# A diffusion block on eight cores: modulation chunks, turns and weight blocks of the first two tiles in another order

## The diff under test

SyncE issues the second tile's first half after eight chunks instead of four, and the second halves of both tiles after twelve instead of eight. TensorE takes three chunks of group 1 right behind the first turn; from then on the four blocks that a group opens are run as: one block of tile 0, the remaining chunks of the next group, the other block of tile 0, the next turn, and then both blocks of tile 1. Before, the turn came between the two blocks of tile 1 (in group 2's pass, between the tiles). VectorE's split of the second tile's first half moves to behind the second `mod_copy`, and its splits of the second halves are spread over two groups. The order on ScalarE and the amount of work stay as they are.

```diff
@@ -537,9 +537,9 @@
 
             first_half(0)
             for c in range(N_FIRST):
-                if c == MOD_CHUNKS:
+                if c == 2 * MOD_CHUNKS:
                     first_half(1)
-                if c == 2 * MOD_CHUNKS:
+                if c == 3 * MOD_CHUNKS:
                     second_half(0)
                     second_half(1)
                 if c >= FIRST_RING:
@@ -777,38 +777,40 @@
             pe.wait_ge(consts_done, 1)
             for k in range(KB):
                 norm_stat(0, k)
-            def first_mods(q):
-                for c in range(MOD_CHUNKS * q, MOD_CHUNKS * q + MOD_CHUNKS):
+            def first_mods(chunks):
+
+                for c in chunks:
                     mod_step(c)
 
-            def first_tile(n, q, between=None):
-
-                if q < 2:
+            def first_block(n, k):
+
+                if k < 4:
                     pe.wait_ge(first_w_hi, n + 1)
                     pe.wait_ge(first_w_lo, n + 1)
                 else:
                     split_ready(n)
+                pe.wait_ge(h_lo_ready, k + 1)
+                for m in range(2):
+                    c = slice(P * m, P * m + P)
+                    three(ps[:, n, m, :], w_hi[:, n, k, c], w_lo[:, n, k, c], h_hi[:, k, :], h_lo[:, k, :], k == 0, k == KB - 1,
+                          tile_done if k == KB - 1 and m == 1 else None)
+
+            pe.wait_ge(csil_done, 2)
+            first_mods(range(4))
+            mod_turn(0)
+            first_mods(range(4, 7))
+            for q in range(FIRST_GROUPS):
+                c = MOD_CHUNKS * (q + 1)
+                if q in (1, 2):
+                    first_mods(range(c, c + 2))
+                first_block(0, 2 * q)
+                if q < FIRST_GROUPS - 1:
+                    first_mods(range(c + (2 if q else 3), c + 4))
+                first_block(0, 2 * q + 1)
+                if q < FIRST_GROUPS - 1:
+                    mod_turn(q + 1)
                 for k in (2 * q, 2 * q + 1):
-                    pe.wait_ge(h_lo_ready, k + 1)
-                    for m in range(2):
-                        c = slice(P * m, P * m + P)
-                        three(ps[:, n, m, :], w_hi[:, n, k, c], w_lo[:, n, k, c], h_hi[:, k, :], h_lo[:, k, :], k == 0, k == KB - 1,
-                              tile_done if k == KB - 1 and m == 1 else None)
-                    if k % 2 == 0 and between is not None:
-                        between()
-
-            pe.wait_ge(csil_done, 2)
-            first_mods(0)
-            mod_turn(0)
-            for q in range(2):
-                first_tile(0, q)
-                first_mods(q + 1)
-                first_tile(1, q, lambda: mod_turn(q + 1))
-            first_tile(0, 2, lambda: first_mods(3))
-            mod_turn(3)
-            first_tile(1, 2)
-            for n in range(2):
-                first_tile(n, 3)
+                    first_block(1, k)
 
             def conv_taps(j):
 
@@ -1733,6 +1735,8 @@
             for q in range(FIRST_GROUPS):
                 dve.wait_ge(mod_read, MOD_CHUNKS * (q + 1))
                 nc.vector.tensor_copy(mod_copy[:, :], at_ps[:, 3, 0:TILE_W]).then_inc(mod_copied, 1)
+                if q == 1:
+                    first_lo(1)
                 dve.wait_ge(mod_summed, q + 1)
                 nc.vector.tensor_copy(set_cols(mods, q, 1), set_ps(1)).then_inc(mods_ready, 1)
                 dve.wait_ge(mods_ready, q + 1)
@@ -1743,11 +1747,8 @@
                 if q == 0:
                     root_there(0)
                 norm(0, range(2 * q, 2 * q + 2))
-                if q == 0:
-                    first_lo(1)
-                elif q == 1:
-                    second_lo(0, 0)
-                    second_lo(1, 1)
+                if q in (1, 2):
+                    second_lo(q - 1, q - 1)
 
             def convolve(j, t0, t1):
 
```

## What the kernel has to compute

```python
for i in range(DEPTH):
    ...
    sh, sc, gt = jnp.split((s_lat @ w_mod[i] + b_mod[i])[:, None, :], 3, axis=-1)
    h = _rms(x, norm_g[i]) * (1.0 + sc) + sh
    ...
def _conv_mixer(h, w_in, dw, db, ln_g, ln_b, w_out):
    a, b, g = jnp.split(h @ w_in, 3, axis=-1)
    y = a * jax.nn.sigmoid(b)
    ...
```

## The kernel as it stood

| | |
|---|---|
| time, median of 3 runs (lowest to highest) | 879.43 us (878.13 to 880.15) |
| the profiled execution's own time | 878.18 us |
| span of its slowest core (all cores) | 876.2 us (866.8 to 876.2) |
| busy: TensorE matmul / VectorE / ScalarE | 809.5 us (92%) / 476.2 us (54%) / 253.1 us (29%) |
| chain that ended last: TensorE / DMA / VectorE / ScalarE | 69% / 14% / 9% / 4% |
| HBM traffic | 208 GB/s over the span |

### Profiler output for the unedited kernel

The page is one execution under the profiler, slowest core; times in us unless marked ns, Lnnn a source line. Parts: engine busy times, 40 slices in busy tenths (PEclk is TensorE's granted clock), DMA queues, the critical chain, the costliest instruction groups (busy, mean ns, idle before and its releaser), DMA issues.

```text
span 876.2 us, 11552 instructions; the slowest of 8 cores (866.8 to 876.2 us)
## 1 busy us (share of the span) xinstructions
PE 809.5 (92%) x4886; PEld 602.8 (69%) x4886; DVE 476.2 (54%) x673; ACT 253.1 (29%) x381; POOL 43.5 (5%) x87
## 2 busy tenths in 40 slices
PE   4799999999999999999999899999999999987665
PEld 1566565665667888787898679888877876654333
DVE  1549999998886788946669253533343202120001
ACT  4224312310383363423434132332230023021001
POOL 0001010100000100010000010000000000000000
PEclk9899999999999999999999999999999999989998
DMA  9967464634215616484482789774546749999994
GB/s 241 320 216 233 153 178 158 192 102 155 79 49 164 221 49 192 152 266 159 132 253 87 258 279 301 237 255 147 193 150 230 214 163 313 341 349 342 324 341 174
DMA packets 33315, 183.15 MB, mean 209 GB/s; under 512 B 3696, under 2 KB 3952, under 8 KB 18032
## 3 DMA queue, kind: packets, MB, share of 16 engines
q1 hardware_dynamic: 21312, 139.15, 49.1%
q0 software_dynamic: 11520, 41.95, 15.4%
q10 hardware_dynamic: 432, 1.31, 0.4%
HBM read 182.13 MB, written 0.26 MB: 208 GB/s over the span
## 4 chain that ended last, share of the span: by engine, by line
PE 69%; DMA 14%; DVE 9%; ACT 4%; issue 2%; SPq 1%; DVEq 0%; ACTq 0%
PE ps L587 14%; PE ps L589 13%; PE ps L588 13%; DMA w_raw<-w_stream 12%; PE ps L931 10%; PE at_ps L823 5%; PE at_ps L694 3%; DMA y_sb<-mod_stream 2%; PE at_ps L1065 2%; DVE y_sb L1765 1%; DVE mod_acc L1639 1%; PE at_ps L1000 1%; ACT w_hi L1161 1%; DVE w_lo L1564 1%; DVE h_lo L1691 1%
## 5 line engine op out<-in xcount | busy, mean ns | idle before, releaser
L587 PE MATMUL ps<-h_hi,w_hi 128*128 128x512 f32 (+1 forms) x544 | 214.5, 394 | 10.0 <-DVE h_lo L1597 5.6
L588 PE MATMUL ps<-h_lo,w_hi 128*128 128x512 f32 (+1 forms) x544 | 204.5, 376 | 0.0
L589 PE MATMUL ps<-h_hi,w_lo 128*128 128x512 f32 (+1 forms) x544 | 204.5, 376 | 0.0
L587 PEld LDWEIGHTS ps<-h_hi,w_hi 128*128 128x128 f32 x544 | 102.8, 189 | 43.5 <-issue 22.8
L1765 DVE SCALAR_TENSOR_TENSOR y_sb<-ypad,cols,y_sb 128x512 f32<-128x512 f32 x192 | 128.3, 747 | 0.0
L589 PEld LDWEIGHTS ps<-h_hi,w_lo 128*128 128x128 f32 x544 | 102.9, 189 | 19.1
L588 PEld LDWEIGHTS ps<-h_lo,w_hi 128*128 128x128 f32 x544 | 103.1, 189 | 18.1 <-issue 1.7
L931 PE MATMUL ps<-w_raw,h_own 128*64 128x256 f32 x736 | 90.1, 397 | 15.7 <-DMA w_raw<-w_stream 13.7
L931 PEld LDWEIGHTS ps<-w_raw,h_own 128*64 128x64 f32 x736 | 54.1, 142 | 46.2 <-issue 11.0
L1564 DVE TENSOR_TENSOR w_lo<-w_raw,w_hi 128x2048 fp32r<-128x2048 f32 x28 | 64.1, 2288 | 28.5 <-ACT w_hi L1161 28.5
L1427 ACT ACTIVATE y_copy<-ps 128x256 f32<-128x256 f32 x35 | 13.4, 384 | 203.2 <-PE ps L931 203.2
(11 more groups left out here) (239 smaller groups left out, 1049.4 us busy)
## 6 DMA issues: line engine op xcount, KB each, us to landing
w_raw<-w_stream SPq DMA_DIRECT2D x119, 1024.0 KB, 10.5
mod_chunk<-mod_stream POOLq DMA_DIRECT2D x80, 512.0 KB, 6.1
y_sb<-mod_stream SPq DMA_DIRECT2D x8, 512.0 KB, 17.0
gs_sb<-mod_stream SPq DMA_DIRECT2D x8, 512.0 KB, 15.6
w_raw<-w_stream SPq DMA_DIRECT2D x6, 512.0 KB, 22.2
x_sb<-x_t SPq DMA_DIRECT2D x4, 512.0 KB, 9.1
rope<-rope_in ACTq DMA_DIRECT2D x1, 512.0 KB, 8.0
decay<-decay_in ACTq DMA_DIRECT2D x1, 512.0 KB, 8.8
```

The lines of the kernel that those rows point to most:

```text
L587: nc.tensor.matmul(out_ap, a_hi, b_hi, start=start, stop=False, skip_group_check=True)
L588: nc.tensor.matmul(out_ap, a_hi, b_lo, start=False, stop=False, skip_group_check=True)
L589: last = nc.tensor.matmul(out_ap, a_lo, b_hi, start=False, stop=stop, skip_group_check=True)
```

## Measured

New time over old: 0.9946, so faster.

The changed kernel takes 874.36 us (median of seven runs, 872.49 to 876.37) against 879.43 us. The ratio, over the means of six executions before (879.16 us) and seven after (874.44 us), is 0.9946, with a 95% interval of 0.9931 to 0.9962, so the change saves 4.7 us, between 3.3 and 6.1. The profiled execution took 875.26 us, with a span of 873.4 us on core 7 (863.4 to 873.4 over the cores).

A forecast was written before the change was run, and what follows sets the result against it. TensorE was bound up to about 65 us by a chain through VectorE and ScalarE. 1.6 + 2.8 - 0.5 - 0.3 = 3.6 us, plus about 1.3 us of clock, gave about 5 us off: 874.6 us, range 871.5 to 877.6.

The forecast's parts named there:

- these two gaps: TensorE's second and third waits for VectorE's low part of h; twelve matmuls and mostly two chunks close both, 2.8 us.
- The three chunks in the first gap: Three group 1 chunks move into TensorE's 2.87 us wait behind the first turn, taking about 1.6 us off the later path.
- their late arrival: The third moved chunk's transfer lands at about 28 us, just when h is ready; up to 0.5 us of delay allowed.
- wait ahead of the last blocks: With the second and third gaps closed, some 0.3 us remains on TensorE before the last pair of blocks.
- the danger: Later halves hold up VectorE's in-order queue, splits ahead of copies and turns; three groups lose 2 us each, 882 us.
- The clock: TensorE's clock stays up with the first gap filled, 55%; about 1.3 us expected of 2.8 us lost at low clock.

## Looking back

### Why the prediction was right, and which terms were mis-sized

The main cause of the gain is the new place of the turns. Before, only six matmuls stood between the second turn and the block that needs its result (the same behind the third), and TensorE waited 1.39 and 1.38 us for VectorE's part of `h`. Now both blocks of tile 1 and two chunks stand there and the waits are gone. With this order and the new transfers, but no chunks in the first gap, the stretch from the first turn to chunk 16 took 40.09 us against 42.83 before: 2.74 of the 4.05 us that the whole change takes off it, at a nearly unchanged mean clock (0.63 against 0.62 from 28 to 34 us). With the transfers of before under the new order of work the two waits were gone as well, so it is the order of work that closes them. The prediction had 2.8 us for these two gaps; this was right.

The three chunks in the first gap were put at 1.6 us of later work removed, less 0.5 us for their late arrival. The mechanism was right, both sizes were off. The arrival cost 0.1 us: the first block starts 4.21 us behind the first turn, 4.08 before (means of the cores). The 1.6 us were scaled from a piece of four chunks that took 2.21 us, partly at half clock; at full clock such a piece takes 1.93 us. And the chunks that stay in the later path now run in five pieces instead of three. On core 2, from its start to the next block, a piece of four took 1.86 us before (43.68 to 45.54), and a piece of two takes 1.00 now (44.95 to 45.95), so four chunks cost 2.00 us in two pieces; each piece also has about 0.2 us of longer spacing around it (0.32 and 0.34 us between starts at its ends, where matmuls in a row have 0.23). By an estimate from these rows, twelve chunks took about 6.2 us before and nine take about 5.6 us now, with the single one at about 0.6: some 0.6 us saved, not 1.6.

The prediction allowed 0.3 us of wait ahead of the last blocks, which is not there. The new wait is elsewhere: the third turn waits 0.47 us (mean of the cores) because the copy that it reads stands, in VectorE's order, behind the split of a weight half that lands late. It was named as the danger, with 2 us for each of three groups, and came in one group at a quarter of that.

The clock was put at 1.3 us, with a 55% chance that it does not fall, because before the change it had fallen in the empty gap and stood at full during the sparse chunks ahead of it. That step failed in its reason; it was read from core 2 alone. On five of the eight cores the clock had fallen during those sparse chunks, before there was any gap. In the changed kernel it fell to 0.50 on all eight cores as well, on six of them before the chunks in the gap began. But it came back sooner, so less of the low clock lay on the blocks: 2.0 us behind the start of the first block instead of 4.4. The mean from 28 to 34 us went from 0.615 to 0.813, 0.198 of 6 us or 1.2 us of work. So the 1.3 us were met by luck, by another way than the one that was given. That the earlier return follows from work in the gap, and not from the later order, is shown by 24 matmuls of no use put there in the kernel before: clock 0.75, and 0.72 us off the stretch. The Trainium skill ("TensorE: Matmul & The Clock Gate", section "What's actually happening") says that the low clock is the default state and activity releases it. The trace agrees for the return: on core 1 of that kernel, low since 22.8 us, the clock was back at 1.00 behind 2.79 us of that work and within the third matmul of a block.

Together: 2.76 - 0.47 (gaps two and three) + 1.2 (clock) + 0.6 - 0.1 (chunks) = 4.0 us, an estimate from these rows, against 4.05 us measured in the stretch and 4.7 us (3.3 to 6.1) in the whole kernel. The prediction had 4.9. The difference of 0.7 us between stretch and kernel lies within the interval; whether something later gains too is not settled.

The new order of transfers is a condition for what the first gap gives: with the transfers of before under the new order of work, TensorE waited for chunks, the first block started 5.82 us behind the first turn, and the stretch took 40.82 us, 2.04 more than with both and 2.01 less than before the change. What the new transfers would do under the old order of work was not measured.

### What to carry to other kernels

Where one engine hands work to others and needs the answer, put the hand-over as early as its inputs allow, and behind it as much independent work as the answer takes (here 3.46 us from the start of the last turn matmuls to the next block, of which six matmuls covered half and twelve with two chunks cover all). Bring transfers into the order in which they are now used, and look at what stands ahead of the hand-over in the queue of the engine that answers: a late weight half there held up an unrelated copy. A gap ahead of dense work on TensorE can cost twice, as idle time and as low clock under the blocks that follow: here the clock was mostly low before the gap began, and the empty gap put off its return, from 31.0 us with useless work in it to 32.6 us (means of the cores). And look at the clock of every core before a forecast rests on it; what core 2 showed as the cause was none on most of the others.

### What was not expected of the hardware

The clock stood low while TensorE was at work: in the changed kernel core 2 ran chunks for 2.62 of 2.80 us at a clock of 0.50. It also fell without an empty gap: in the kernel before, on five cores, between 21.3 and 23.3 us, while chunks came in one after the other with waits of at most 1.34 us between them. Work of no use in the gap made a kernel's stretch shorter, by 0.72 us as a mean of eight cores. And a short piece of chunk matmuls (32 columns) among those of the blocks (128 columns) cost some 0.2 us beside its own time: at its ends 0.32 and 0.34 us lie between starts on core 2, where matmuls in a row have 0.23.
